# Seven quarter products instead of eight in the feed-forward up projection of a two-block transformer kernel

### What is the reference?

```python
def _conv_ffn(h, w_up, conv_w, conv_b, w_down):       # D_FF = 2816, h is 256 x 1024
    up = h @ w_up                                      # 256 x 5632
    up = causal depthwise convolution of width 3 (up, conv_w) + conv_b
    gate, val = up[..., :D_FF], up[..., D_FF:]
    return (jax.nn.silu(gate) * val) @ w_down

# second block: six vectors of length 1024 for c and c_ctx, used by its norms
mod = silu(c) @ w_mod + b_mod                          # w_mod is 1024 x 6144
```

### What was edited?

Chunks 2 to 21 see the up product as a 2 x 2 block product: rows of blocks are the two halves of the contraction, columns the gate and value halves of the chunk (weights) and the two halves of the tokens (activations). Seven products of quarter size (each 4 matmuls of 128 x 128 weights against 128 tokens) replace eight. VectorE makes the sums of activations once and four sums of weights per chunk, two chunks ahead, and merges the products, which ScalarE has read out of PSUM in three parts; convolution and gate follow one chunk later than before. Round 0 of the modulation moves ahead of the feed-forward, beside the cross attention, with two weight buffers; rounds 1 and 2 use three buffers and are spread over the chunks. The Fourier tables are loaded after the last up chunk.

```diff
+SEVEN = list(range(2, FF_CHUNKS))
+MODULATED_AT = {3: [8, 9], 7: [10, 11], 9: [12], 11: [13, 14], 13: [15, 16], 15: [17, 18], 17: [19, 20], 19: [21, 22],
+                22: [23]}
...
-        mod_w = [flat(s, 0, DC) for s in (HOLD, M, KX, PT)]
+        mod_w = [flat(s, 0, DC) for s in (M, KX, PT)]
...
+        ff_b = [[wide(HOLD, 0), wide(HOLD, 2), wide(HOLD, 4)], [wide(HOLD, 6), wide(SQ, 0), wide(SQ, 2)]]
+        ff_a = [wide(VX, 2 * i).rearrange("p (k t) -> p k t", k=4) for i in range(4)]
+        ff_u = [wide(SQ, 4), wide(SQ, 6)]
+        ff_read = [wide(BIG, 14), ff_second_read]
...
+            for n in range(2, DC):
+                pool.wait_ge(s_mod, mod_steps(n - 1))
+                load_mod(n)
...
+            pool.wait_ge(s_ff_up, FF_CHUNKS)
             pool.dma_start(DFT[:, 0:5, :], dft_in[:, 0:5, :]).then_inc(s_in["dft"], 16)
...
+            def ff_bank_free(f):
+
+                if f - 2 in SEVEN:
+                    pe.wait_ge(s_ff_sums, MERGES[f - 2] + 4)
+                    pe.wait_ge(s_ff_read, 3 * SEVEN.index(f - 2) + 3)
+                else:
+                    pe.wait_ge(s_ff_conv, f - 1)
+
+            def ff_seven(f, w):
+
+                i = SEVEN.index(f)
+                own, shared = bank[2 * ((f + 1) % 2)], bank[2 * ((f + 1) % 2) + 1]
+                t1, t2, t4 = ff_b[i % 2]
+                s1, s2, s3, s4 = ff_a
+
+                def product(to, b, a, start=False):
+                    for k in range(4):
+                        mm = pe.matmul(to, b[:, k * P:(k + 1) * P], a[:, k, :], start=(start and k == 0), stop=True,
+                                       skip_group_check=True)
+                    return mm
+
+                product(own[:, 0:P], weight_part(w, 0, 0), token_half(0, 0), start=True).then_inc(s_ff_seven, 1)
+                pe.wait_ge(s_ff_sums, WEIGHT_SUMS[f] + 4)
+                product(shared[:, 0:P], t2, s2, start=True)
+                product(shared[:, P:2 * P], weight_part(w, 0, 1), s3)
+                product(shared[:, 2 * P:3 * P], t1, s1).then_inc(s_ff_seven, 1)
+                pe.wait_ge(s_ff_read, 3 * i + 1)
+                product(own[:, 0:P], weight_part(w, 1, 0), token_half(1, 0))
+                pe.wait_ge(s_ff_read, 3 * i + 2)
+                product(shared[:, 2 * P:3 * P], weight_part(w, 1, 1), s4)
+                product(shared[:, P:2 * P], t4, token_half(1, 1)).then_inc(s_ff_up, 1)
...
+            sum_modulation(0, bank[5]).then_inc(s_mod_sum, 1)
             outputs = {NUMBER[name] % 4: name for name in ("xo0", "xo1", "xo2", "xo3")}
...
+            turn_modulation(0, bank[6]).then_inc(s_mod_turned, 1)
             ff_pair(1, first=True, early=True)
-            for s in range(2, 6):
-                ff_pair(s)
-            ff_pair(6, between=first_modulation)
-            pe.wait_ge(s_mod_taken, 1)
-            for s in range(7, 11):
+            for s in range(2, 11):
                 ff_pair(s)
...
+            def read_first(f):
+                i = SEVEN.index(f)
+                act.wait_ge(s_ff_seven, 2 * i + 1)
...
+            def read_shared(f):
+                i = SEVEN.index(f)
+                act.wait_ge(s_ff_seven, 2 * i + 2)
+                act.activation(ff_read[i % 2][:, P:4 * P], bank[2 * ((f + 1) % 2) + 1][:, 0:3 * P],
+                               ACT.Copy).then_inc(s_ff_read, 1)
...
+            for f in range(1, FF_CHUNKS):
+                if f in SEVEN:
+                    read_first(f)
+                if f - 2 in SEVEN:
+                    ff_silu(f - 2, (f - 2) % 4)
+                if f in SEVEN:
+                    read_shared(f)
+                if f - 1 in SEVEN:
+                    ff_base(f - 1, (f - 1) % 4, f - 1, f < 5)
...
+                if f in SEVEN:
+                    read_own(f)
...
-            add_products(["wo0", "wo1", "wo2", "wo3"], "xn")
+            dve.wait_ge(s_silu_c, 1)
+            add_products(["wo0", "wo1", "wo2", "wo3"], "xn", lambda j: modulate(0, j) if j < 3 else None)
...
+            modulate(0, 3)
...
+            modulate(0, 4)
             query_mean(0)
             query_scale(0)
+            modulate(0, 5)
...
             cross_normalise(3)
+            modulate(0, 6)
+            modulate(0, 7)
...
+            def ff_weight_sums(f):
+                i = SEVEN.index(f)
+                w, slot, here = ff_ring(f)
+                t1, t2, t4 = ff_b[i % 2]
+                dve.wait_ge(chunk_here[slot], here)
+                if i >= 2:
+                    dve.wait_ge(s_ff_up, SEVEN[i - 2] + 1)
+                b00, b10, b01, b11 = [weight_part(w, k_half, half) for half in range(2) for k_half in range(2)]
+                dve.tensor_tensor(t1, b01, b00, SUB).then_inc(s_ff_sums, 1)
...
+                dve.tensor_tensor(b01, b11, b01, SUB).then_inc(s_ff_sums, 1)
+                dve.tensor_tensor(t2, b11, t1, SUB).then_inc(s_ff_sums, 1)
...
+                dve.tensor_tensor(t4, b10, t2, SUB).then_inc(s_ff_sums, 1)
+
+            def ff_merge(f):
+                i = SEVEN.index(f)
+                one, six, seventh, fifth = [ff_read[i % 2][:, j * P:(j + 1) * P] for j in range(4)]
+                dve.wait_ge(s_ff_read, 3 * i + 2)
+                dve.tensor_tensor(six, six, one, ADD).then_inc(s_ff_sums, 1)
...
             ff_taps(0, 0)
+            ff_input_sums()
+            ff_weight_sums(2)
+            ff_weight_sums(3)
+            dve.wait_ge(s_mod_turned, 1)
+            step(taken(0, bank[6]), s_mod_taken, [0])
...
+                    if f - 1 in SEVEN:
+                        ff_taps(f - 1, (f - 1) % 4)
+                    if f in SEVEN:
+                        ff_merge(f)
...
                 ff_gate(f - 1, (f - 1) % 4)
...
+                if f > 1 and f + 2 in SEVEN:
+                    ff_weight_sums(f + 2)
```

More of the change, by code:

```diff
@@ L115 @@
 FF_AFTER = len(STREAM)
+SEVEN = list(range(2, FF_CHUNKS))
+WEIGHT_SUMS, MERGES, _n = {2: 4}, {}, 8
+for _f in range(1, FF_CHUNKS):
+    if _f in SEVEN:
+        MERGES[_f] = _n
+        _n += 4
+    if _f + 2 in SEVEN:
+        WEIGHT_SUMS[_f + 2] = _n
+        _n += 4
+MODULATED_AT = {3: [8, 9], 7: [10, 11], 9: [12], 11: [13, 14], 13: [15, 16], 15: [17, 18], 17: [19, 20], 19: [21, 22],
+                22: [23]}
 STREAM += (
@@ L281, in reused @@
             return tab[:, at:at + n]
-        PICK = reused(T).rearrange("p (t s) -> p t s", t=2)
         router_w_at, router_g_at = reused(T), reused(T)
@@ L291, in build_program @@
         spare = router_b
+        ff_second_read = tab[:, 2 * T + 96:2 * T + 96 + 512]
+        PICK = reused(T).rearrange("p (t s) -> p t s", t=2)
         picked = reused(64).rearrange("p (t e) -> p t e", t=2)
@@ L307, in build_program, with mod_home @@
         single_slab = [flat(H, 0, DC), flat(MIX, 0, DC), flat(CT, 0, DC)]
-        mod_w = [flat(s, 0, DC) for s in (HOLD, M, KX, PT)]
-        mod_sum = [[flat(BIG, 2 * DC, DC), flat(MIX, 0, DC)], [flat(MIX2, 0, DC)], [flat(BIG, 2 * DC, DC)]]
+        mod_w = [flat(s, 0, DC) for s in (M, KX, PT)]
+        def mod_home(n):
+            if n < DC:
+                i = 1 - n % 2
+                return (flat(HOLD, 0, DC) if i else mod_w[0]), i, n // 2 + 1
+            i = (n - DC) % 3
+            return mod_w[i], i, (n - DC) // 3 + 1 + (DC // 2 if i < 2 else 0)
+        mod_sum = [[flat(BIG, 2 * DC, DC), flat(BIG, DC, DC)], [flat(MIX2, 0, DC)], [flat(BIG, 2 * DC, DC)]]
         wide_gate_n, wide_gate_f = flat(M, 0, 4), flat(M, 4, 4)
@@ L346, in build_program @@
         s_mod_read = sem("modulation_read")
-        mod_here = [sem(f"modulation_here{i}") for i in range(4)]
+        mod_here = [sem(f"modulation_here{i}") for i in range(3)]
         s_mod_sum = sem("first_modulation_summed")
@@ L383, in build_program @@
         s_ff_down = sem("ff_down_done")
+        s_ff_sums = sem("ff_sums_done")
+        s_ff_seven = sem("ff_seven_product_done")
+        s_ff_read = sem("ff_seven_product_read")
         s_gate_v = sem("top_exp_ready")
@@ L481, in build_program, with token_half, weight_part, ff_ring @@
         ff_act = [BIG[:, 8 + i, :] for i in range(4)]
+        wide = lambda s, i: s[:, i:i + 2, :].rearrange("p a n -> p (a n)")
+        ff_b = [[wide(HOLD, 0), wide(HOLD, 2), wide(HOLD, 4)], [wide(HOLD, 6), wide(SQ, 0), wide(SQ, 2)]]
+        ff_a = [wide(VX, 2 * i).rearrange("p (k t) -> p k t", k=4) for i in range(4)]
+        ff_u = [wide(SQ, 4), wide(SQ, 6)]
+        ff_read = [wide(BIG, 14), ff_second_read]
+        def token_half(k_half, t):
+            return H[:, 4 * k_half:4 * k_half + 4, t * P:(t + 1) * P]
+        def weight_part(w, k_half, half):
+            at = (half * DC + 4 * k_half) * P
+            return w[:, at:at + 4 * P]
+        def ff_ring(f):
+            q = f if f < 2 else 2 + 3 * (f // 2 - 1) + f % 2
+            c = FF_FIRST + q
+            return ring[:, (c % RING + FRONT_SLOT) % RING, :], c % RING, 16 * (c // RING + 1)
+        def ff_source(f, half):
+            if f == 0:
```

(153 more changed lines are left out.)

### Where does the old version spend its time?

One profiled execution on the slowest core, in us unless ns is written; L12 is line 12 of the kernel. 1 busy time (PEld: TensorE's weight loads), 2 busy tenths in 40 slices (PEclk: granted clock), 3 DMA queues, 4 the chain that ended last, 5 costly groups with the idle time before them and its releaser, 6 DMA issues.

```text
span 1545.3 us, 18172 instructions
## 1 busy us (share of the span) xinstructions
PE 1498.7 (97%) x7042; PEld 837.4 (54%) x7042; DVE 465.5 (30%) x894; ACT 320.1 (21%) x660; POOL 22.3 (1%) x43
## 2 busy tenths in 40 slices
PE   9999999999999999899999899999989999999997
PEld 8667888888888755444333243433324433433432
DVE  3664125665642243522111121211211212121212
ACT  2443142111113353211011011101101101110112
POOL 0000000000000000000000000000000000000000
PEclk9999999999999999999999999999999999999999
DMA  9635444777751355899999999999999999999996
GB/s 379 282 111 197 156 166 165 272 268 267 270 202 55 109 217 194 347 405 428 428 428 428 428 425 422 428 430 428 428 428 427 411 426 429 426 427 427 428 427 273
DMA packets 46720, 513.52 MB, mean 332 GB/s; under 512 B 5264, under 2 KB 5408, under 8 KB 8384
## 3 DMA queue, kind: packets, MB, share of 16 engines
q1 hardware_dynamic: 41984, 482.53, 76.0%
q0 software_dynamic: 4672, 30.06, 5.2%
HBM read 511.51 MB, written 1.06 MB: 332 GB/s over the span
## 4 chain that ended last, share of the span: by engine, by line
PE 80%; DMA 15%; DVE 2%; ACT 1%; issue 1%; SPq 0%; DVEq 0%; ACTq 0%
PE bank L1369 31%; PE bank L745 13%; DMA ring<-in_gate_w 13%; PE bank L1005 9%; PE bank L1014 5%; PE bank L1333 3%; PE bank L1493 3%; PE bank L1401 3%; PE bank L1220 2%; PE bank L856 2%; DMA ring<-in_down_w 2%; PE bank L1386 2%; PE bank L1173 1%; PE bank L1162 1%; PE bank L1113 1%
## 5 line engine op out<-in xcount | busy, mean ns | idle before, releaser
L1369 PE MATMUL bank<-ring,probs_slab 128*64 128x512 f32 x2824 | 630.5, 596 | 25.5 <-DMA ring<-in_gate_w 14.5
L1369 PEld LDWEIGHTS bank<-ring,probs_slab 128*64 128x64 f32 x2824 | 194.8, 137 | 412.9 <-issue 373.9
L2588 DVE TENSOR_TENSOR squares<-bank,tab 128x512 f32<-128x512 f32 x31 | 21.4, 692 | 463.9 <-PE bank L1386 463.8
L1005 PE MATMUL bank<-normed,ring 128*128 128x256 f32 x672 | 146.9, 379 | 0.0
L1005 PEld LDWEIGHTS bank<-normed,ring 128*128 128x128 f32 x672 | 127.6, 190 | 18.0 <-issue 0.8
L745 PE MATMUL bank<-normed,ring 128*128 128x256 f32 x384 | 84.5, 381 | 0.4 <-ACT normed L1658 0.4
L745 PEld LDWEIGHTS bank<-normed,ring 128*128 128x128 f32 x384 | 72.2, 190 | 11.7 <-ACT normed L1658 1.2
L1014 PE MATMUL bank<-big_slab,ring 128*128 128x256 f32 x352 | 77.6, 379 | 0.0
L2596 DVE TENSOR_TENSOR squares<-bank,tab 128x512 f32<-128x512 f32 x31 | 21.4, 692 | 180.6 <-PE bank L1386 180.6
L1014 PEld LDWEIGHTS bank<-big_slab,ring 128*128 128x128 f32 x352 | 66.9, 190 | 9.1
L1979 ACT ACTIVATE squares<-bank 128x512 f32<-128x512 f32 x31 | 18.5, 597 | 227.2 <-PE bank L1369 227.2
(11 more groups left out here) (396 smaller groups left out, 1274.2 us busy)
## 6 DMA issues: line engine op xcount, KB each, us to landing
ring<-in_down_w SPq DMA_DIRECT2D x61, 2048.0 KB, 17.3
ring<-in_up_w SPq DMA_DIRECT2D x60, 2048.0 KB, 19.0
ring<-in_gate_w SPq DMA_DIRECT2D x58, 2048.0 KB, 18.9
ring<-in_front_w SPq DMA_DIRECT2D x72, 1024.0 KB, 5.0
held_slab<-in_mod_w POOLq DMA_DIRECT2D x6, 1024.0 KB, 8.6
memory_slab<-in_mod_w POOLq DMA_DIRECT2D x6, 1024.0 KB, 8.2
cross_keys_slab<-in_mod_w POOLq DMA_DIRECT2D x6, 1024.0 KB, 7.1
probs_turned_slab<-in_mod_w POOLq DMA_DIRECT2D x6, 1024.0 KB, 7.6
```

Source lines behind the costliest of these rows:

```text
L1005: mm = pe.matmul(bank[bank_at][:, half * T:(half + 1) * T], w[:, (half * DC + k) * P:(half * DC + k + 1) * P], H[:, k, :], start=(k == 0), ...
L1369: mm = pe.matmul(to[half * SLOTS:(half + 1) * SLOTS, :], tokens(k), weights[:, half * D + i * HALF:half * D + (i + 1) * HALF], start=(k == ...
```

### How long did it take before?

| | |
|---|---|
| time, median of 3 (lowest to highest) | 1548.9 us (1546.61 to 1551.16) |
| profiled execution: its time, its span | 1547.08 us, 1545.3 us |
| granted TensorE clock | 0.999 |
| TensorE matmul busy | 1498.7 us (97%) |
| VectorE busy | 465.5 us (30%) |
| ScalarE busy | 320.1 us (21%) |
| HBM read | 511.51 MB, 332 GB/s over the span |
| from 250 to 460 us (feed-forward): PE, DVE, ACT busy; DMA | 210.00, 125.06, 30.59 us; 251 GB/s |
| from 700 to 1500 us (experts): PE busy; DMA | 771.55 of 800 us; 427 GB/s |

### What happened to the run time?

Slower: a run takes 0.55% more time than it did.

The kernel became slower: 1556.63 us median against 1547.07 us, ratio 1.0055 with a 95% interval of 1.0044 to 1.0067. Both medians are of six executions; the ratio, which is not their quotient, leaves out one of the changed kernel that took 2306.28 us at a granted clock of 0.665. The profiled execution took 1556.18 us, its span is 1554.3 us (before 1545.3).

The account below looks back on a forecast made before the run. The prediction took TensorE to bound the kernel where the change acts. Its terms, -11 us for the chunks and +4.5 us for start and tail, summed to -6.5 us, giving 1542.4 us, range 1533 to 1551.

Parts of the forecast that it names:

- Each chunk saves 0.56 us, 11 us in all: Up chunks on TensorE: 56 records of 0.115 us replace 32, 7.0 us becomes 6.44, over twenty chunks.
- The weight sums fit on VectorE in steady state, since a pair of chunks costs it 13 us of TensorE's 20: VectorE, sums two chunks ahead: about 13 us a pair, against TensorE's 13 us of up and 7 of down.
- 4 us at the start, for the sums of chunk 2: Feed-forward start: sums come some 12 us after chunk 0 ends, TensorE has 8 us to do; 4 us charged.
- 0.5 us for the tail after chunk 21: End of the up chunks: a longer tail after chunk 21, charged at 0.5 us.
- The moved modulation round costs nothing: Beside the output projections: the moved round falls into idle VectorE time; nothing charged.
- A microsecond saved in the feed-forward arrives at the end nearly whole: Up chunks to kernel end: TensorE alone is the chain, and what it has read starts the expert part.
- The strongest way to end slower: Twenty chunks each wait about 0.6 us for sums or a bank to be read; 1554.5 us; slower overall had 0.17.

### Why was the prediction wrong?

The forecast was 1542.4 us, faster; measured were 1556.63 us, 0.55% slower than before. The main cause is the order of ScalarE's work in the up chunks. The SiLU of an earlier chunk (the activation on ScalarE that VectorE's multiply of gate and value needs) was queued behind ScalarE's copy of the current chunk's first product out of PSUM, and that product comes only after TensorE's 7 us down product. VectorE idled 40.0 us for it in nine waits, did its weight sums and modulation late, and TensorE then stood still ahead of the sixth of the seven products in nine chunks, about 15.5 us in all with the slower restarts. With this one order turned round, the SiLU ahead of the copy and no work removed, the nine waits are gone and the kernel takes 1540.86 us.

- **Each chunk saves 0.56 us, 11 us in all.** Right, and a little low for the pace. A chunk's up product went from 6.91 to 6.25 us, twenty chunks saved 13.2 us. The price of a 128-column matmul was taken from another part of the trace (0.115 us a record); here it was 0.1116 us.
- **The weight sums fit on VectorE in steady state, since a pair of chunks costs it 13 us of TensorE's 20.** This is the step that failed. It added up busy time, left the modulation rounds out of the sum (two steps of 2.35 us in most pairs), and took VectorE as free to work whenever it had something to do. But the sums stand behind a gate that waits for ScalarE, and ScalarE takes its queue in order: a SiLU whose input was ready at 343.07 us started only at 347.80, right behind the copy ahead of it at 347.63. The Trainium skill, in the table that opens the page "TensorE: Matmul & The Clock Gate", calls the queues of ScalarE and VectorE strict FIFOs (first in, first out), and the trace agrees. In a pair with two full steps VectorE had 17.2 us of work, which fits, and 4.19 us of idle time behind the late SiLU (6.6 us in the first pair), which does not: 21.4 us together against the 19.4 us that TensorE needs for two chunks and a down product. The difference of 2.0 us is TensorE's wait with its slower restart. Where one modulation step took 1.28 us instead of 2.35, TensorE's wait was 0.45 us instead of 1.7.
- **4 us at the start, for the sums of chunk 2.** Near, and in part by luck: the wait was 3.12 us, less than charged, and the products behind it ran at a lower granted clock and took 1.73 us more, which the forecast did not have; 4.85 us together. With these sums made ahead of the cross attention's residual, on top of the turned order, the kernel takes 1535.28 us.
- **0.5 us for the tail after chunk 21.** None was seen: the last two down products run back to back.
- **The moved modulation round costs nothing.** Right. Alone, with eight products everywhere, it gave 1547.17 us, ratio 0.9994 (0.9985 to 1.0004).
- **A microsecond saved in the feed-forward arrives at the end nearly whole.** It held within 2 us: the changed kernel entered the second block 7.6 us later and ended 9.0 us later; with the order turned round it entered 8.2 us earlier and ended 6.2 us earlier, 1.7 us of it lost in a stretch of lower granted clock in the expert part.
- **The strongest way to end slower: modulation pushes VectorE and ScalarE behind, each of twenty chunks waits 0.6 us, 1554.5 us.** This is nearly what came, in nine chunks with up to 2.24 us each. But it was put down to the amount of work. The run with the SiLU ahead of the copy has the same work on VectorE and no such wait. And when both copies were put ahead of the SiLU, which frees the copy that TensorE named and makes the SiLU later still, the kernel took 1580.64 us: VectorE's wait for the SiLU grew from 40.0 to 57.0 us, and TensorE's waits moved to the down product (20.1 us) and the weight sums.

### What carries over to other kernels?

When a change makes an engine's work a step longer in the pipeline, a sum of busy times per period does not say that it fits: follow each engine's queue in order, and ask of every instruction whether the one ahead of it can be held by a long job elsewhere. Where a wait names a short copy, walk the chain back to where an engine first stood idle with its input ready; moving the named copy made things worse here (1580.64 us), moving the instruction at the root repaired them (1540.86 us). An instruction whose input is ready belongs ahead of one that waits for a later stage.

### What did the runs show of the hardware?

- An f32 matmul of 128 x 128 weights leaves two records of 0.1116 us for 128 columns and of 0.216 us for 256, with a new weight load for each: half the columns took 0.0036 us a record more than half the time. Of the eighth that the column count promises, 12.5%, the seven products kept 9.6%: 6.25 instead of 6.91 us.
- The granted clock fell behind some waits of TensorE, and each fall that was followed cost about 1.7 us. From 255 to 275 us it was 0.91 in the changed kernel, behind the wait of 2.95 us; one product then took 1.70 us against 0.89, nearly half the rate, as at the lower of the two clock levels (1.2 of 2.4 GHz). With the weight sums of chunk 2 made earlier the wait was 0.29 us, and the clock 1.00 in the same stretch.
- The length of the wait alone does not say whether the clock falls. With both copies out of PSUM queued ahead of the SiLU, five waits of 2.8 us ended ahead of down products: two of these took 8.80 and 8.83 us, and three kept the usual pace (7.14 us twice, and 64 records in 14.05). Behind a wait of 2.56 us in the same run a down product took 8.62 us. In the changed kernel no product behind waits of up to 2.1 us was slower, apart from the 0.1 us of the restart; but in the expert part the same 32 records took 8.78 us behind a wait of 1.81 us in the run with the SiLU ahead of the copy, and 7.09 us behind a wait of 1.82 us in the run that also had the earlier sums.

Timeline of TensorE in the expert part, with the SiLU ahead of the copy, and behind it with the earlier sums as well:

```profile
641.57 0.66 PE L1466 MATMUL bank<-tab,squares 128*128 128x128 f32 x4 [1.81 <-ACT squares L2096]
642.15 8.78 PE L1449 MATMUL bank<-ring,probs_slab 128*64 128x512 f32 x32
```

```profile
637.28 0.66 PE L1466 MATMUL bank<-tab,squares 128*128 128x128 f32 x4 [1.82 <-ACT squares L2096]
637.87 7.09 PE L1449 MATMUL bank<-ring,probs_slab 128*64 128x512 f32 x32
```

Windows of the changed kernel, and behind it of the kernel with the SiLU ahead of the copy and the weight sums of chunk 2 made earlier (stretch, length, busy us of PE, PEld, DVE, ACT, POOL, granted clock, DMA share, GB/s):

```profile
255.00:275.00 20.00, 17.05 (x123) 16.39 (x122) 16.53 (x33) 6.17 (x14) 0.00 (x0) 0.91 0.34 122
```

```profile
255.00:275.00 20.00, 19.71 (x148) 18.69 (x147) 18.00 (x40) 6.73 (x15) 0.00 (x0) 1.00 0.42 149
```
